# A decoder layer on 8 cores: the output projection's residual added by accumulating DMAs instead of by VectorE

### What is the reference?

```python
y = jnp.concatenate([rms_norm(ya, g_mix_a), rms_norm(yb, g_mix_b)], axis=-1)
mix = jnp.einsum('bse,ed->bsd', y, w_out)
x = layer_norm(ALPHA * x + mix, ln1_g, ln1_b)      # ALPHA = 2 ** 0.25, eps 1e-5
x = layer_norm(ALPHA * x + swiglu(x, w_up, w_down), ln2_g, ln2_b)
```

### What was edited?

The residual is no longer loaded into buffers of its own and added by VectorE. ScalarE copies the PSUM bank into the `z` tile, and once both tiles of a chunk `n` are there, a DMA issued by GpSimd adds the residual's 512 KB onto them in SBUF. The statistics of a chunk are recorded one chunk later, just ahead of the next chunk's DMA. The factor ALPHA goes: the group norms' gains are divided by it, and the epsilon of the first layer norm by its square. The `finish` of the first half moves from step 0 to step 2 of the second half, the jobs of that half begin at step 2, and the `finish` of the second half moves from block i = 1 to i = 3 of the feed-forward part's first step. On the host two halves of the residual's rows are swapped for the first ten chunks, as their tiles lie in the opposite order.

```diff
+EPS1 = LN_EPS / (ALPHA * ALPHA)
...
-    def dma(self, q, out, in_, reads, writes, semkey, joins=(), group=None):
+    def dma(self, q, out, in_, reads, writes, semkey, joins=(), group=None, add=False):
...
+        if add:
+            fn = lambda: eng.dma_start(out=out, in_=in_, accum_op=ALU.add)
...
-    S_.dve(... in0=k.gmix, scalar1=32.0, ...)
+    S_.dve(... in0=k.gmix, scalar1=32.0 / ALPHA, ...)
...
+        lag = []
+
+        def run_lag():
+            while lag:
+                n_ = lag.pop(0)
+                for h_ in range(2):
+                    stats(ss, h_, *zz[(n_, h_)])
+
         for si, (n, hh) in enumerate(steps):
             bk = OUT_BK[si % 6]
-            xr_, bxr_ = k.xr[16 * st + n]
-            xr_ = xr_[:, hh * 512:(hh + 1) * 512]
...
-            if si == 0:
+            if si == 2:
                 while fins:
                     fins.pop(0)()
-            if st == 1:
-                run_jobs(2 if si < 5 else 1)
+            if st == 1 and si >= 2:
+                run_jobs(2 if si < 9 else 1)
...
-            S_.dve(lambda z=z, xr_=xr_, bk=bk: nc.vector.scalar_tensor_tensor(out=z, in0=xr_, scalar=ALPHA, in1=bank(k, bk), op0=ALU.mult,
-                                                                            op1=ALU.add), [bxr_, k.bBK[bk]], [bz])
-            stats(ss, hh, z, bz)
+            S_.act(lambda z=z, bk=bk: nc.scalar.activation(out=z, in_=bank(k, bk), func=AF.Copy), [k.bBK[bk]], [bz])
             used[n] = used.get(n, 0) + 1
             if used[n] == 2:
-                load_xr(k, 16 * st + n + 3)
+                run_lag()
+                o0, o1 = [zo(st, n, h_) for h_ in range(2)]
+                both = view(k, min(o0, o1), abs(o1 - o0) // 2, F32).rearrange("p (a b) -> p a b", a=2)
+                S_.dma("pool", both[:, :, 0:512], k.xres_d[n, :, st * TS:(st + 1) * TS].rearrange("p (a b) -> p a b", a=2),
+                       [], [zz[(n, h_)][1] for h_ in range(2)], "xadd", add=True)
+                lag.append(n)
+        run_lag()
...
+        xres[0:10, :, 0:TS] = np.concatenate([xres[0:10, :, TS // 2:TS], xres[0:10, :, 0:TS // 2]], 2)
```

More of the change, by code:

```diff
@@ L136, in pool @@
         return self._add("pool", fn, reads, writes, joins)
-    def dma(self, q, out, in_, reads, writes, semkey, joins=(), group=None):
+    def dma(self, q, out, in_, reads, writes, semkey, joins=(), group=None, add=False):
         eng = {"sp": self.nc.sync, "pool": self.nc.gpsimd, "act": self.nc.scalar}[q]
-        i = self._add(q, lambda: eng.dma_start(out=out, in_=in_), reads, writes, joins, semkey=semkey)
+        if add:
+            fn = lambda: eng.dma_start(out=out, in_=in_, accum_op=ALU.add)
+        else:
+            fn = lambda: eng.dma_start(out=out, in_=in_)
+        i = self._add(q, fn, reads, writes, joins, semkey=semkey)
         if group is not None:
@@ L480, in phase1 @@
     S_.act(lambda: nc.scalar.activation(out=k.esink, in_=k.esink, func=AF.Exp), [bs], [bs])
-    S_.dve(lambda: nc.vector.tensor_scalar(out=k.gmix, in0=k.gmix, scalar1=32.0, scalar2=None, op0=ALU.mult), [bs], [bs])
+    S_.dve(lambda: nc.vector.tensor_scalar(out=k.gmix, in0=k.gmix, scalar1=32.0 / ALPHA, scalar2=None, op0=ALU.mult), [bs], [bs])
     k.bvs, k.bka, k.bkb = [], [[] for _ in range(8)], []
@@ L1270, in out_open @@
     rs_open(k, range(4, 8))
-    k.xr = {}
     for c in KCB:
@@ L1281, in y_load @@
     k.S.dma("sp", k.y[st][:, c, :], k.ys_d[c, :, st * TS:(st + 1) * TS], [k.bys[c]], k.by[st][c], "y")
[L1284 to L1291, removed]
 def out_loads(k):
@@ L1309, in out_loads @@
     wfill(k)
-    for n in range(3):
-        load_xr(k, n)
     for c in KCB + KCA[:7]:
@@ L1425, in flush, with finish @@
             f()
-    def finish(ss, hh, bk0, both=False):
+    def finish(ss, hh, bk0, both=False, eps=LN_EPS):
         flush(ss)
@@ L1439, in finish @@
                                                       op1=ALU.subtract), [k.bBK[bk0 + 1], btb], [brs])
-        S_.act(lambda: nc.scalar.activation(out=rs, in_=rs, func=AF.Ln, bias=LN_EPS, scale=1.0), [brs], [brs])
+        S_.act(lambda: nc.scalar.activation(out=rs, in_=rs, func=AF.Ln, bias=eps, scale=1.0), [brs], [brs])
         if both:
@@ L1511, in run_acts @@
             acts.pop(0)()
+    zo = lambda st, n, hh: o_h + (2 * n + hh if st else 12 + (16 * hh + n + 22) % 32) * 2048
     for st in range(2):
@@ L1545, in phase3 @@
                     wgate(k, 0, 0)
-            z, bz = slot("z%d_%d_%d" % (st, n, hh), o_h + (2 * n + hh if st else 12 + (16 * hh + n + 22) % 32) * 2048)
+            z, bz = slot("z%d_%d_%d" % (st, n, hh), zo(st, n, hh))
             zz[(n, hh)] = (z, bz)
-            S_.dve(lambda z=z, xr_=xr_, bk=bk: nc.vector.scalar_tensor_tensor(out=z, in0=xr_, scalar=ALPHA, in1=bank(k, bk), op0=ALU.mult,
-                                                                            op1=ALU.add), [bxr_, k.bBK[bk]], [bz])
-            stats(ss, hh, z, bz)
+            S_.act(lambda z=z, bk=bk: nc.scalar.activation(out=z, in_=bank(k, bk), func=AF.Copy), [k.bBK[bk]], [bz])
             used[n] = used.get(n, 0) + 1
             if used[n] == 2:
-                load_xr(k, 16 * st + n + 3)
+                run_lag()
[5 more added lines that the diff above has]
+        run_lag()
         assert not jobs
         b0 = 4 if st == 0 else 6
-        fins += [lambda ss=ss: finish(ss, 0, 4), lambda ss=ss, b0=b0: finish(ss, 1, b0)]
+        fins += [lambda ss=ss: finish(ss, 0, 4, eps=EPS1), lambda ss=ss, b0=b0: finish(ss, 1, b0, eps=EPS1)]
         if st == 0:
@@ L1856, in phase3 @@
                             u_sums(st, f + 1, "P")
+                            if st:
+                                while fins:
+                                    fins.pop(0)()
+                        if i == 3:
+                            wdone(k, key)
                             while fins:
                                 fins.pop(0)()
-                        if i == 3:
-                            wdone(k, key)
                     x_sums(((G0, B11, B22, ALU.add),))
```

### Where does the old version spend its time?

One profiled execution on the slowest core, in us unless ns is written; L12 is line 12 of the kernel. 1 busy time (PEld: TensorE's weight loads), 2 busy tenths in 40 slices (PEclk: granted clock), 3 DMA queues, 4 the chain that ended last, 5 costly groups with the idle time before them and its releaser, 6 DMA issues.

```text
span 2774.7 us, 41861 instructions; the slowest of 8 cores (2769.8 to 2774.7 us)
## 1 busy us (share of the span) xinstructions
PE 2713.9 (98%) x14877; PEld 1298.1 (47%) x14991; DVE 1989.6 (72%) x2758; ACT 843.2 (30%) x1229; POOL 569.9 (21%) x588
## 2 busy tenths in 40 slices
PE   8999999999998999999999999999999999999995
PEld 3444444445666444444444444444444444444442
DVE  5866665898888736788866666666988765767767
ACT  0312222787666237333200122111333100212115
POOL 3100000232112557311100101056000000000165
PEclk9999999999999999999999999999999999999998
DMA  9964145567667648799989776788789798555834
GB/s 154 192 118 88 48 86 132 115 129 150 135 144 188 196 144 250 125 155 156 150 167 212 135 122 114 129 229 209 166 170 167 144 194 187 86 83 90 176 113 122
DMA packets 254159, 407.23 MB, mean 147 GB/s; under 512 B 91969, under 2 KB 129985, under 8 KB 253378
## 3 DMA queue, kind: packets, MB, share of 16 engines
q0 software_dynamic: 92336, 193.64, 44.8%
q1 hardware_dynamic: 146066, 179.44, 22.0%
q10 hardware_dynamic: 15552, 31.46, 3.5%
HBM read 490.84 MB, written 104.27 MB: 214 GB/s over the span
## 4 chain that ended last, share of the span: by engine, by line
PE 92%; DVE 3%; DMA 3%; issue 2%; ACT 1%; POOL 0%; DVEq 0%; ACTq 0%; POOLq 0%; SPq 0%
PE sp L1570 57%; PE sp L1376 8%; PE sp L902 8%; PE sp L640 6%; PE sp L576 5%; DMA arena<-xT 2%; PE sp L1094 1%; PE sp L522 1%; PE sp L1112 1%; PE sp L945 1%; PE sp L971 1%; PE sp L620 1%; PE sp L1036 1%; PE sp L661 0%; PE sp L1042 0%
## 5 line engine op out<-in xcount | busy, mean ns | idle before, releaser
L1570 PE MATMUL sp<-arena 128*128 128x512 f16 x7408 | 1600.0, 379 | 0.0
L1570 PEld LDWEIGHTS sp<-arena 128*128 128x128 f16 (+1 forms) x7408 | 724.6, 98 | 875.7 <-issue 3.1
L1844 DVE TENSOR_TENSOR arena<-sp,arena 128x512 f32<-128x512 f32 (+1 forms) x348 | 236.4, 688 | 161.4 <-PE sp L1570 140.9
L1930 DVE TENSOR_TENSOR arena<-arena,sp 128x512 f32<-128x512 f32 x257 | 169.7, 682 | 147.6 <-PE sp L1570 147.4
L902 PE MATMUL sp<-arena 128*128 128x512 bf16 x970 | 228.5, 379 | 7.1 <-DVE arena L356 1.8
L140 POOL DMA_DIRECT2D arena<-wup x88 | 66.7, 758 | 771.8 <-DVE arena L1583 461.3
L1376 PE MATMUL sp<-arena 128*128 128x512 bf16 x1003 | 220.6, 379 | 3.4 <-DVE arena L1365 2.4
L640 PE MATMUL sp<-arena 128*128 128x512 bf16 x1001 | 220.1, 379 | 1.2
L1878 ACT ACTIVATE arena<-sp 128x512 f32<-128x512 f32 x86 | 51.4, 598 | 416.7 <-PE sp L1570 416.7
L363 ACT ACTIVATE arena<-sp,arena 64x512 f32<-64x512 f32 x136 | 92.9, 683 | 271.9 <-PE sp L640 243.8
L1419 POOL TENSOR_TENSOR arena<-arena 128x512 f32<-128x512 f32 x117 | 149.5, 1278 | 112.8 <-DVE arena L1930 74.0
(11 more groups left out here) (153 smaller groups left out, 2601.7 us busy)
## 6 DMA issues: line engine op xcount, KB each, us to landing
arena<-wup POOLq DMA_DIRECT2D x88, 1024.0 KB, 11.2
arena<-wdn POOLq DMA_DIRECT2D x22, 1408.0 KB, 16.6
z2s<-arena SPq DMA_DIRECT2D x39, 512.0 KB, 13.2
arena<-wob SPq DMA_DIRECT2D x32, 512.0 KB, 4.7
arena<-xres SPq DMA_DIRECT2D x32, 512.0 KB, 5.7
x1s<-arena ACTq DMA_DIRECT2D x64, 256.0 KB, 5.2
arena<-z2s SPq DMA_DIRECT2D x29, 512.0 KB, 12.9
arena<-wdb POOLq DMA_DIRECT2D x10, 1408.0 KB, 12.0
```

The lines of the kernel that those rows point to most:

```text
L1570: ins = nc.tensor.matmul(bank(k, bk), w, x, start=(first and i == 0), stop=(last and i == len(ws) - 1), skip_group_check=True)
L1844: S_.dve(lambda: nc.vector.tensor_tensor(out=o, in0=a, in1=b, op=op), [ba, bb], [bo])
L1930: S_.dve(lambda: nc.vector.tensor_tensor(out=v, in0=v, in1=o, op=op), [b, bo], [b])
```

### How fast was the old version?

| | |
|---|---|
| time, two runs | 2806.16 and 3042.54 us, median 2924.35 us |
| profiled execution, time | 2775.74 us |
| profiled execution, span of the slowest core | 2774.7 us (cores 2769.8 to 2774.7 us) |
| TensorE busy | 2713.9 us, 98% |
| VectorE busy | 1989.6 us, 72% |
| ScalarE busy | 843.2 us, 30% |
| GpSimd busy | 569.9 us, 21% |
| chain that ended last | TensorE 92%, VectorE 3%, DMA 3% |

### What was expected?

TensorE bounds the projection before; after, GpSimd's serial loop does: 32 rounds of 13 to 14 us, about 430 us, 200 us more. From the profiled 2776 us and a timed 2806 us it predicted 2985 us, range 2890 to 3090 us.

### Faster or slower?

The edit cost 5.7% of the run time.

| | before | after |
|---|---|---|
| median of the timed runs | 2791.23 us (10 runs) | 2944.35 us (11 runs) |
| ratio of after to before | | 1.0573, 95% interval 1.0526 to 1.062 |
| profiled execution, time | 2775.74 us | 2943.86 us |
| profiled execution, span of the slowest core | 2774.7 us | 2942.8 us |
| projection, first to last matmul start | 901.7 to 1131.3 us | 899.5 to 1253.3 us |

The kernel is slower by 5.7%; between the two profiled executions it is 168 us, 6.1%. The ratio, and the times given for the experiments, leave out runs in which the cores of a die had a lower clock. Of the 168 us between the two profiled executions, 124.2 us lie in the projection (353.8 us against 229.6 us from the first to the last matmul), 31.6 us in a gap before the feed-forward part's first matmul, and 15.7 us in that part (1624.6 us against 1608.9 us); the start and the tail give back 3.4 us.

What follows compares the result with a forecast made beforehand.

Steps and rivals of the forecast that it cites:

- VectorE's relief is worth nothing, since TensorE bounds the projection: Output projection: TensorE busy 112.97 of 115 and 114.71 of 116 us, so removing VectorE's 43.8 us shortens nothing.
- A round is transfer plus issue plus four additions, in series: GpSimd's loop per chunk: landing 5.3 us (plain load), issue 0.8 us, additions 5.1 us; no transfer overlaps the statistics.
- 13 to 14 us a round, and 11.2 us at the least: GpSimd's round in the projection: estimated with 7 to 8 us to landing; least with 5.3 us; TensorE's round 7.2 us.
- 200 us more in all: Output projection: 32 rounds take about 430 us against TensorE's 231 us; 128 us more at the bound of 11.2 us.
- The way to no loss: additions at half their time and transfers landing in 4 us: GpSimd's loop, VectorE quieter: a 7.4 us round, kernel about 2785 us; chance of within 2% given as 0.06.
- The accumulation makes the transfer longer: Transfer on GpSimd's queue must also read SBUF: 7 to 8 us to landing, against 5.3 us for a plain load.
- ScalarE's squares wait in front of the evictions, and six banks hold three rounds: Projection: squares wait for the transfer ahead of the next evictions; banks hold three rounds at most, holding TensorE to GpSimd's loop.
- The later place of the statistics' matmuls hides a few microseconds: End of each projection half: the statistics' last matmuls, placed later, hide a few us.

### Why was the prediction right?

It forecast 2985 us within 2890 to 3090 us, slower; measured were 2944.35 us at the median and 1.0573 times the kernel before (1.0526 to 1.062). **The main cause is a loop in GpSimd's program order:** the statistics of a chunk wait for that chunk's accumulating transfer, and the next transfer's issue stands behind them. So 5.8 us of flight and about 5 us of additions came one after the other, 10.9 us in a typical round of the first half, and 12.1 us on the mean of all rounds, where TensorE's matmuls need 7.2 us. The difference of 4.9 us times 32 rounds is about 156 us; the projection and the gap behind it grew by 155.8 us. With the issue moved ahead of the previous chunk's statistics the kernel took 2850 us; with one more chunk between them, and the same 32 transfers, 2823 to 2829 us, 1.0158 times the kernel before.

Point by point:

- *VectorE's relief is worth nothing, since TensorE bounds the projection.* Right. TensorE waited only 3.4 us in the projection before the change. Without any transfer of the residual, with the evictions on ScalarE and 43.8 us of work gone from VectorE, the kernel still took 1.0065 times the kernel before (1.0036 to 1.0094).
- *A round is transfer plus issue plus four additions, in series.* The series of transfer and additions was right; the issue is no term of its own (next point). With two of the four additions left out, rounds with the same time of flight fell to 8.4 us, the mean from 12.1 to 10.3 us and the kernel to 2885 us.
- *13 to 14 us a round, and 11.2 us at the least.* The mis-sized term. The sum took 7 to 8 us to landing and added 0.8 us for the issue on top; landing is counted from the issue, and was 6.1 us at the median. So rounds of 10.6 to 11.0 us, below the bound of 11.2 us, were common in the first half. The mean of the 31 intervals between issues (922.9 to 1296.8 us) was still 12.1 us: the interval at the change of halves was 20.6 us (18.8 us also with the issue moved ahead, so that one is not the loop's), and in the second half transfers landed after 5.5 to 8.9 us, one after 13.3 us.
- *200 us more in all.* The rounds cost 156 us, and the sum had nothing for the feed-forward part, which grew by 15.7 us; start and tail gave back 3.4 us. It also started in part from a run of 2806 us, while the profiled execution before took 2776 us. That 2944 us came as near to 2985 us as it did is partly luck: the missing term offset part of the oversized round.
- *The way to no loss: additions at half their time and transfers landing in 4 us.* Neither came. The additions took 1.26 us after the change and 1.27 us before, and the fastest transfer landed after 5.5 us.
- *The accumulation makes the transfer longer.* Right in kind: plain transfers in the same place landed after 4.7 us instead of 6.1, and the kernel took 2905 us, 39 us less. The Trainium skill, page "DMA: Bandwidth & Descriptors", section "Anatomy of one DMA — SWDGE (gpsimd) path", gives a fit of 2.0 us plus the bytes over 436 GB/s for one DMA from GpSimd, an estimate of 3.2 us for 512 KB. The trace shows more: beside the other traffic of this kernel the plain transfers took 3.9 us at the least and 4.7 us at the median, and these decide.
- *ScalarE's squares wait in front of the evictions, and six banks hold three rounds.* Right. TensorE waited 86.0 us for evictions in the projection, and the last of the backlog appears as one wait of 31.5 us for an eviction just before the feed-forward part. But ScalarE passes the delay on and isn't its source: with the squares on VectorE the waits for evictions fell to 33.6 us, TensorE waited 95.1 us in one piece for the first half's sums instead, and the kernel took 2976 us (the additions beside VectorE's squares were slower too, 5.85 us for four instead of 4.88 us).
- *The later place of the statistics' matmuls hides a few microseconds.* Wrong. TensorE waited 7.8 and 1.6 us for the sums of the first half and 2.7 and 3.0 us for those of the second, as the sums were late by the loop; before the change, a single wait of 0.7 us stood at these matmuls, so there was nothing to hide.
- *Not foreseen:* the order of ScalarE holds a second loop. With GpSimd's issue moved ahead, the first half's rounds fell to 6.2 us, but most of the second half's stayed at 10.2 us, as the issue waited for an eviction behind a square whose buffer GpSimd's additions free. Also not foreseen: the residual now shares GpSimd's queue with weight loads. One transfer issued at 1243.4 us, next on the queue after two 1 MB loads of feed-forward weights that were issued at 1231.0 us and took 18.7 us, landed after 13.3 us, where 6.1 us was the median. This is read from the trace and wasn't tried by itself.

The same transfers can't simply go back to SyncE's queue: the Trainium skill, page "DMA: Bandwidth & Descriptors", section "SWDGE vs HWDGE vs iDMA", has accumulation during a DMA on GpSimd's path only. No run here tried another queue.

### What carries over to other kernels?

When a DMA takes over an addition, look at which engine issues it and what stands around the issue in that engine's program order: an engine that both issues a transfer and consumes it adds the time of flight to its own work, unless the next issue stands ahead of the consumer. Keep at least one whole round between issue and consumer on every engine in the loop; here the issue moved one chunk ahead on GpSimd mended the first half (2850 us against 2944 us), and one more chunk most of the second (2823 to 2829 us). And taking work from an engine that waits for the bottleneck bought nothing here, whatever its busy share said.

### What did the runs show of the hardware?

- Accumulating 512 KB of float32 onto SBUF tiles took 1.4 us longer to land than writing them plainly on the same queue (6.1 against 4.7 us at the median, 5.5 against 3.9 us at the least).
- A DMA's issue on GpSimd is recorded with 0.8 to 1.4 us, but overlaps with the next work. With the issue moved ahead, additions right behind it were recorded with 1.7 to 1.9 us each instead of 1.26 us and still started 1.23 us apart, and a whole round of one issue and four additions was 6.0 to 6.3 us.
- Two of a round's four GpSimd additions that ran beside a 128x512 float32 square on VectorE took 1.77 and 1.71 us instead of 1.26 us. With the squares on ScalarE all four took 1.26 us.
- TensorE's granted clock stayed at 1.00 while the projection kept it full and fell to a mean of 0.69 in a stretch in which it was busy 12.67 of 38 us. Its 1,024 projection matmuls were busy 248.0 us instead of 220.6 us (1,003 recorded before). Within the loop that could be borne: the slowest stretch of 32 matmuls took 9.9 us, less than a round of 10.9 us. At the entry of the feed-forward part the first 64 matmuls took 16.1 us, where 32 took 7.1 us before the change.
